# Bank order at head borders, late stores of four normed units, and gains spread by TensorE in a two-layer mLSTM and gMLP trunk

### What does this kernel compute?

```python
for i in range(DEPTH):                      # DEPTH = 2
    if i % 2 == 0:
        xn = rmsnorm(h, mlstm_norm_g[j]); h = h + mlstm_layer(xn, ...)
    else:
        xn = rmsnorm(h, gmlp_norm_g[j]);  h = h + gmlp_layer(xn, ...)
return rmsnorm(h, final_norm_g)
# mlstm_layer: p = xn @ w_in (2048 -> 16400), columns q|k|v|o|z|gates; q, k through a causal conv of 4 and SiLU;
#   8 heads of (256, 512): chunked matrix memory; y = norm(cell * sigmoid(o)) * head_g * silu(z); y @ w_out
# gmlp_layer: p = xn @ w_in (2048 -> 12288), columns u|v|z; v normed, mixed in chunks of 128; u*sv*silu(z) @ w_out
```

### Which lines change?

Four things. (1) From the second head on, the `acc` ring starts with the three PJ banks, the next in turn first, and then PN, PK0, PK1. (2) The normed rows of the first four units of the prefix go to buffers of their own (in columns of `xe` that are filled later), and their stores are issued after the scales of units 6 to 9. (3) The gains of the first norm are loaded as one row of 8 KB, and TensorE spreads it over the partitions with four matmuls against ones; ScalarE and VectorE copy two banks each. (4) In the second layer's output projection the row sum is placed one add later, and the final scale one step later, save for the last group of the last pass.

```diff
+    def head(self, n):
+        a = self.turn["pj"] % 3
+        self.ring["acc"] = ["PJ%d" % ((a + k) % 3) for k in range(3)] + ["PN", "PK0", "PK1"]
+        self.turn["acc"] = 0
+        self.turn["pj"] = a + n % 6
...
+LATE = 4
+def xn_place(i):
+    return 3 + i if i < LATE else i % 3
...
+    def gain_row(self, c):
+        self.o.now("gain", c)
+        for k, bank in enumerate(("PJ0", "PJ1", "PJ2", "PN")):
+            self.banks.take(bank, ("gb", c, k))
+            self.o.now("gb", c, k)
...
         def n3(i):
             o.now("scale", "pf", i)
-            o.now("xnstore", i)
+            if i >= LATE:
+                o.now("xnstore", i)
+            if 6 <= i < 6 + LATE:
+                o.now("xnstore", i - 6)
...
         self.load_chunk()
         self.load_chunk()
+        self.gain_row("pf")
         n1(0)
-        o.now("gain", "pf")
         o.now("ident")
...
         for h in range(H):
             o.now("hg", p, h)
+            if h:
+                banks.head(n)
...
             if l:
-                o.now("rsum", p, l, s)
-                for half in range(2 if p == len(self.passes) - 1 and s == n - 1 else 1):
-                    o.later(2, lambda half=half: o.now("final", p, s, half))
+                last = p == len(self.passes) - 1
+                alone = last and s in groups_of(n)[-1]
+                if alone:
+                    o.now("rsum", p, l, s)
+                else:
+                    o.later(1.9, lambda: o.now("rsum", p, l, s))
+                for half in range(2 if last and s == n - 1 else 1):
+                    o.later(2 if alone else 3, lambda half=half: o.now("final", p, s, half))
                 return
...
+                           [xe[:, 4 * i:4 * i + 4, PAD:PAD + 512] for i in range(LATE)])
...
+            elif kind == "gb":
+                _, c, k = ev
+                pe.wait_ge(dve_done, ("ones",))
+                pe.wait_ge(gain_in, ("gain", c))
+                P = opened(ev)
+                te.matmul(P[:, :], lhsT=M.onesf[0:1, :], rhs=norms[c].gbc[0:1, k * 512:(k + 1) * 512], start=True,
+                          stop=True).then_inc(*mm_done.tells(ev))
...
-                ts.dma_start(out=norms[c].gbc, in_=src).then_inc(*gain_in.tells(("gain", c)))
+                k = 1 if c in ("pf", "fr") else 128
+                ts.dma_start(out=norms[c].gbc[0:k, :], in_=src[0:k, :]).then_inc(*gain_in.tells(("gain", c)))
```

More of the change, by code:

```diff
@@ L563, in first_rows @@
         self.load_chunk()
+        self.gain_row("fr")
         n1(0)
-        o.now("gain", "fr")
         o.now("ident")
@@ L914, with __init__, xn, chunk @@
 class Norm:
-    def __init__(self, rows, xnb, gbc, junk, src):
-        self.rows, self.xnb, self.gbc, self.junk, self.src = rows, xnb, gbc, junk, src
+    def __init__(self, rows, xnb, gbc, junk, src, late=()):
+        self.rows, self.xnb, self.gbc, self.junk, self.src, self.late = rows, xnb, gbc, junk, src, late
+    def xn(self, i):
+        return self.late[i] if i < len(self.late) else self.xnb[i % len(self.xnb)]
+    def chunk(self, i, k):
+        x = self.xn(i)
+        return x[:, k // 4, k % 4 * 128:k % 4 * 128 + 128] if i < len(self.late) else x[:, k * 128:(k + 1) * 128]
+    def over(self, i, t):
+        return t.rearrange("p (a b) -> p a b", b=512) if i < len(self.late) else t
+    def old(self, i):
+        j = i - len(self.xnb)
+        return j if j >= len(self.late) else None
 class Dram:
@@ L953, in __init__ @@
         many = {"w_in": NW, "xr_in": 5, "xr_out": 5, "row_in": NM, "h_out": 4, "row_out": NM, "c_in": 2, "c_out": 2, "cst_out": 2,
-                "xn_out": 3, "xn_in": UNITS, "pf_in": 5, "fr_in": 4, "en_in": 2, "ne_in": 3, "gain_in": 1, "hg_in": 1,
+                "xn_out": 3 + LATE, "xn_in": UNITS, "pf_in": 5, "fr_in": 4, "en_in": 2, "ne_in": 3, "gain_in": 1, "hg_in": 1,
                 "ws_in": 1, "bs_in": 1, "consts_in": 1, "ident_in": 1, "wg_in": 1, "y_in": 3, "x_in": 4}
@@ L1001, in emit @@
         norms["pf"] = Norm(rows, xnb, gbc, M.w[4][:, 0:4, :].rearrange("p a b -> p (a b)"),
-                           lambda i: Dm.xp[plan.pf_unit[i] * 128:(plan.pf_unit[i] + 1) * 128, :])
+                           lambda i: Dm.xp[plan.pf_unit[i] * 128:(plan.pf_unit[i] + 1) * 128, :],
+                           [xe[:, 4 * i:4 * i + 4, PAD:PAD + 512] for i in range(LATE)])
         xnl, xne = view(M.R1, 0, [nl, 2048], BF16), view(M.R4, 0, [ne, 2048], BF16)
@@ L1129, in tensor_program @@
                 nrm = norms[c]
-                x = nrm.xnb[i % len(nrm.xnb)]
                 pe.wait_ge(dve_done, ("ident",))
@@ L1136, in tensor_program @@
                         k = half * 8 + j
-                        ins = te.transpose(out=pt[:, j, :], in_=x[:, k * 128:(k + 1) * 128], identity=M.ident[:])
+                        ins = te.transpose(out=pt[:, j, :], in_=nrm.chunk(i, k), identity=M.ident[:])
                     ins.then_inc(*mm_done.tells(("T", c, i, half)))
+            elif kind == "gb":
[5 more added lines that the diff above has]
+                          stop=True).then_inc(*mm_done.tells(ev))
             elif kind == "gates":
@@ L1368, in scalar_program @@
             kind = ev[0]
-            if kind == "sq":
+            if kind == "gb":
+                _, c, k = ev
+                if k % 2 == 0:
+                    use = uses[ev]
+                    act.wait_ge(mm_done, use.filled)
+                    ta.activation(out=norms[c].gbc[:, k * 512:(k + 1) * 512], in_=M.bank[use.bank][:, :],
+                                  func=AF.Copy).then_inc(*empties(use, act_done, ("gbo", c, k)))
+            elif kind == "sq":
                 _, c, i = ev
-                nrm, nx = norms[c], len(norms[c].xnb)
-                junk = nrm.xnb[i % nx] if nrm.junk is None or (c == "pf" and i >= 10) else nrm.junk
+                nrm, old = norms[c], norms[c].old(i)
+                junk = nrm.xn(i) if nrm.junk is None or (c == "pf" and i >= 10) else nrm.junk
                 act.wait_ge(landed(c, i), ("row", c, i))
@@ L1375, in scalar_program @@
                     after_square(("sq", c, i))
-                elif i >= nx:
-                    if plan.by_dma(c, i - nx):
-                        act.wait_ge(turned(c, i - nx), ("turn", c, i - nx))
+                elif old is not None:
+                    if plan.by_dma(c, old):
+                        act.wait_ge(turned(c, old), ("turn", c, old))
                     else:
-                        act.wait_ge(mm_done, ("T", c, i - nx, 1))
+                        act.wait_ge(mm_done, ("T", c, old, 1))
                     if c == "pf":
-                        act.wait_ge(xn_out[i % 3], ("xn", i - 3))
+                        act.wait_ge(xn_out[xn_place(old)], ("xn", old))
                 ta.activation(out=junk, in_=nrm.rows[plan.slot_of[c, i]], func=AF.Square, scale=D ** -0.5,
@@ L1389, in scalar_program @@
                 act.wait_ge(mm_done, use.filled)
+                if c == "pf" and plan.pf_unit[i] < LATE:
+                    for k in (0, 1):
+                        act.wait_ge(xn_out[xn_place(k)], ("xn", k))
                 ta.activation(out=xdst(c, i, 0), in_=pt, func=AF.Copy).then_inc(
@@ L1633, in vector_program @@
             kind = ev[0]
-            if kind == "ident":
+            if kind == "gb":
+                _, c, k = ev
+                if k % 2:
+                    use = uses[ev]
+                    dve.wait_ge(mm_done, use.filled)
+                    tv.tensor_copy(out=norms[c].gbc[:, k * 512:(k + 1) * 512], in_=M.bank[use.bank][:, :]).then_inc(
+                        *empties(use, dve_done, ("gbo", c, k)))
+            elif kind == "ident":
                 dve.wait_ge(ident_in, ("ident",))
@@ L1642, in vector_program @@
                 nrm = norms[c]
[L1643 to L1647, removed]
+                old = nrm.old(i)
+                if c in ("pf", "fr"):
+                    dve.wait_ge(act_done, ("gbo", c, 2))
+                    dve.wait_ge(dve_done, ("gbo", c, 3))
+                else:
+                    dve.wait_ge(gain_in, ("gain", c))
+                if old is not None:
+                    if plan.by_dma(c, old):
+                        dve.wait_ge(turned(c, old), ("turn", c, old))
                     else:
-                        dve.wait_ge(mm_done, ("T", c, i - nx, 1))
+                        dve.wait_ge(mm_done, ("T", c, old, 1))
                     if c == "pf":
-                        dve.wait_ge(xn_out[i % 3], ("xn", i - 3))
+                        dve.wait_ge(xn_out[xn_place(old)], ("xn", old))
                 dve.wait_ge(pool_done, ("rs", c, i))
                 row = nrm.rows[i % 4 if c[0] == "nb" else plan.slot_of[c, i]]
-                tv.scalar_tensor_tensor(out=nrm.xnb[i % nx], in0=row, scalar=smn(c, i, 2), in1=nrm.gbc, op0=ALU.mult,
-                                        op1=ALU.mult).then_inc(*dve_done.tells(("scale", c, i)))
```

(13 more changed lines are left out.)

### What did one profiled run look like?

The page is one execution under the profiler, slowest core; times in us unless marked ns, Lnnn a source line. Parts: engine busy times, 40 slices in busy tenths (PEclk is TensorE's granted clock), DMA queues, the critical chain, the costliest instruction groups (busy, mean ns, idle before and its releaser), DMA issues.

```text
span 4678.1 us, 67985 instructions; the slowest of 8 cores (4605.8 to 4678.1 us)
## 1 busy us (share of the span) xinstructions
PE 4567.2 (98%) x25460; PEld 2322.3 (50%) x25460; DVE 1628.0 (35%) x2967; ACT 1465.6 (31%) x3285; POOL 634.4 (14%) x843
## 2 busy tenths in 40 slices
PE   5899999999999999999999999999999999999998
PEld 3564445555555544444444445555555444455543
DVE  4771033334434421103444224444334211044322
ACT  4651033333333321442222113444333214322211
POOL 1000012211111111100000022112121111000001
PEclk8999999999999999999999999999999999999999
DMA  8665375566667568654555997776676786564688
GB/s 211 130 113 100 70 159 74 83 90 91 91 86 93 77 139 180 124 82 74 73 73 72 221 251 126 97 105 95 97 88 88 136 184 119 90 91 75 88 146 219
DMA packets 502413, 537.88 MB, mean 115 GB/s; under 512 B 86464, under 2 KB 447296, under 8 KB 495296
## 3 DMA queue, kind: packets, MB, share of 16 engines
q0 software_dynamic: 368144, 335.63, 51.2%
q1 hardware_dynamic: 116512, 166.09, 13.1%
q10 hardware_dynamic: 17424, 31.73, 2.0%
HBM read 791.01 MB, written 60.56 MB: 182 GB/s over the span
## 4 chain that ended last, share of the span: by engine, by line
PE 92%; DMA 4%; DVE 1%; issue 1%; ACT 1%; SPq 0%; POOL 0%; DVEq 0%; ACTq 0%; POOLq 0%
PE ps_PJ L1242 22%; PE ps_PJ L1340 18%; PE ps_PJ L1316 8%; PE ps_PK L1316 5%; PE ps_PJ L1325 4%; PE ps_PJ L1232 4%; PE ps_PJ L1177 3%; PE ps_PK L1232 3%; PE ps_PK L1325 3%; PE ps_PK L1242 3%; PE ps_PJ L1199 2%; PE ps_PN L1316 2%; PE ps_PN L1232 2%; PE ps_PN L1242 2%; PE ps_PN L1325 2%; PE ps_PK L1199 1%
## 5 line engine op out<-in xcount | busy, mean ns | idle before, releaser
L1242 PE MATMUL ps_PJ<-sb_w,sb_xnT 128*128 128x512 bf16 x4784 | 1074.4, 379 | 1.1 <-ACT sb_scr L1505 1.1
L1340 PE MATMUL ps_PJ<-sb_xnT,sb_w 128*128 128x512 bf16 (+1 forms) x4096 | 850.3, 366 | 0.0
L1242 PEld LDWEIGHTS ps_PJ<-sb_w,sb_xnT 128*128 128x128 bf16 x4784 | 462.5, 98 | 534.9 <-issue 1.5
L1340 PEld LDWEIGHTS ps_PJ<-sb_xnT,sb_w 128*128 128x128 bf16 x4096 | 395.5, 98 | 402.4
L1942 POOL DMA_DIRECT2D sb_w<-w_in x288 | 256.7, 897 | 2327.4 <-PE ps_PJ L1340 332.8
L1316 PE MATMUL ps_PJ<-sb_w,sb_YT 128*128 128x512 bf16 x1984 | 447.0, 379 | 2.3 <-DMA sb_w<-w_out 1.6
L1717 DVE SCALAR_TENSOR_TENSOR sb_scr<-ps_PJ,sb_convw,sb_scr 128x384 f32<-128x384 f32 (+1 forms) x504 | 283.3, 566 | 112.2 <-ACT sb_scr L1450 73.4
L1316 PEld LDWEIGHTS ps_PJ<-sb_w,sb_YT 128*128 128x128 bf16 x1984 | 193.5, 98 | 234.2 <-issue 3.2
L1316 PE MATMUL ps_PK<-sb_w,sb_YT 128*128 128x512 bf16 x1280 | 291.3, 379 | 0.7 <-DMA sb_w<-w_out 0.7
L1232 PE MATMUL ps_PJ<-sb_xnT,sb_w 128*128 128x256 bf16 (+2 forms) x1536 | 216.3, 301 | 12.0 <-DMA sb_w<-w_in 11.5
L1325 PE MATMUL ps_PJ<-sb_w,sb_xnT 128*128 128x512 bf16 x944 | 207.3, 379 | 0.0
(11 more groups left out here) (253 smaller groups left out, 5525.8 us busy)
## 6 DMA issues: line engine op xcount, KB each, us to landing
sb_w<-w_in POOLq DMA_DIRECT2D x224, 1024.0 KB, 13.8
sb_w<-w_out POOLq DMA_DIRECT2D x64, 1024.0 KB, 15.7
sb_w<-w_in POOLq DMA_DIRECT2D x64, 512.0 KB, 12.0
h_scr<-sb_scr ACTq DMA_DIRECT2D x105, 256.0 KB, 6.3
sb_scr<-h_scr SPq DMA_DIRECT2D x28, 768.0 KB, 11.6
sb_YT<-xp SPq DMA_DIRECT2D x16, 1024.0 KB, 11.3
sb_scr<-xm SPq DMA_DIRECT2D x60, 256.0 KB, 6.4
sb_scr<-h_scr SPq DMA_DIRECT2D x58, 256.0 KB, 8.3
```

The source lines that it names most:

```text
L1242: ins = te.matmul(P[:, :], lhsT=S[p].x(kc, s), rhs=ws[kc // 8][:, kc % 8, :], start=(kc == 0), stop=(kc == KC - 1))
L1340: ins = te.matmul(P[:, 0:m * 128], lhsT=ws[kc // 8][:, kc % 8, dc * 128:(dc + 1) * 128], rhs=S[p].x(kc, u0, m), start=(kc == 0), stop=(kc ...
```

### What were the times without the change?

| | |
|---|---|
| time, median of 3 runs | 4684.48 us (4676.89 to 4689.02) |
| the profiled execution | 4682.23 us, span of its slowest core (core 1) 4678.1 us |
| spans of the even cores | 4605.8 to 4618.5 us |
| spans of the odd cores | 4669.9 to 4678.1 us |
| TensorE busy, core 1 | 4567.2 us (98%) |
| VectorE, ScalarE, GpSimd busy | 1628.0, 1465.6, 634.4 us |
| TensorE busy in the first 15 us, and in 15 to 42 us | 0.32 us, 8.10 us |

### What was expected?

TensorE was taken to bound the kernel, with only its idle time on the late-ending odd cores to be won. Start 6, borders 9 and row sums 0 made 15 us: 4684.5 - 15 = 4669.5 us, predicted 4669, range 4655 to 4683.

### What happened to the run time?

The edit hardly moved the run time (-0.36%).

The changed kernel takes 4666.48 us (median of 7 runs, from 4660.21), the kernel before 4679.02 us beside it (median of 7, from 4676.89): ratio 0.9964, 95% interval 0.9953 to 0.9975, so 12 to 22 us faster. The predicted time was 4669 us. By the ratio the change takes off 0.36%, or 16.8 us.

A forecast was written before the change was run, and what follows sets the result against it.

The forecast's parts named there:

- The start: Before the prefix's first projection: with fewer bytes queued, weights land sooner and TensorE starts earlier, taken at 6 us.
- The sum by DMA time: First 42 us: 2.5 MB of 7.11 MB leave the full DMA stretch, worth 7.2 us of DMA time.
- The stores: Normed-row stores return between 60 and 100 us, DMA at 0.98; chain mostly VectorE and ScalarE, so little given back.
- The borders: Head borders: query and key projection waits 7.6 us and 3.2 us for banks; new order saves 9 of 10.8 us.
- The row sums: Second projection: later row sums take a wait out of VectorE where TensorE doesn't wait, 0 us.
- The way to be slower: From 60 to 100 us stores collide, TensorE's clock stays low: 12 us lost against 7 gained, about 4690 us; slower 0.05.

### Why was the prediction right, and where it was not?

**The outcome.** Forecast were 15 us less (4669 us) by two parts: weights that land sooner at the start, and no waits at head borders. Measured are 4666.5 us, ratio 0.9964, which is 16.8 us less. That the time itself came within 3 us is in part luck: the sum started from 4684.5 us, and the kernel before, measured again beside the changed one, took 4679.0 us. Those two parts are the main cause: the kernel with both but with the old place of the row sums ends its odd cores 17.3 us (± 3.3) sooner, against 19.4 us (± 3.4) for the whole change on another chip. They share about evenly: with the borders and the row sums alone the odd cores end 8.6 us (± 2.4) sooner, and the new first norm takes another 10.8 us (± 3.5) off.

**The start, taken at 6 us: right, a little small.** The sum by DMA time said 7.2 us. The prefix's key projection starts at 33.4 us in the mean of 18 cores instead of 40.9 us, 7.5 us sooner, and the next stage of the prefix starts as much sooner: nothing is given back there. The four matmuls that spread the gains are hidden, as the prediction had it: on core 1 the first square starts 2.7 us later (at 10.51 us instead of 7.79), the second 6.0 us sooner (12.59 instead of 18.59), and the last wait before the projection is still one for weights. The split between the parts was not as the bytes say: with the gain row alone the projection started 4.5 us sooner, with the stores 3.0 us more. Taking bytes off the queue of SyncE sped up weights that GpSimd issued: the two loads took 25.8 us from issue to landing (core 3) instead of 32.7 (core 1). The Trainium skill, "DMA: Bandwidth & Descriptors", section "Issuing engines are not separate DMA queues", says that DMAs of all issuing engines run on the same 16 DMA engines and interleave. The trace agrees, with these 6.9 us.

**The stores, expected to cost little when they come back: right.** Between 60 and 100 us the DMA share is 0.89 where it was 0.97, and the clock 0.75 where it was 0.71 (core 3).

**The borders, taken at 9 of 10.8 us: the term was mis-sized twice.** From the first v projection to the output projection the first pass takes 4.4 us less and the second 11.4 us less, 15.8 us in place of 9. TensorE's idle time in these two stretches fell from 12.4 to 0.2 us on core 1; the 10.8 us of the prediction were two rows of it. The rest went because a wait can cost more than its length. The last border of the second pass, kernel before, core 1, TensorE's timeline:

```profile
3566.93 4.26 PE L1232 MATMUL ps_PN<-sb_xnT,sb_w 128*128 128x384 bf16 x16 [3.36 <-DVE sb_YT L1815]
3571.02 5.37 PE L1232 MATMUL ps_PK<-sb_xnT,sb_w 128*128 128x384 bf16 x32
```

and its granted clock (the third number from the end):

```profile
3563.50:3567.00 3.50, 0.14 (x5) 0.11 (x2) 2.71 (x6) 0.12 (x1) 2.94 (x3) 0.94 0.10 11
3567.00:3571.00 4.00, 4.00 (x16) 1.99 (x16) 0.23 (x1) 0.00 (x0) 0.00 (x0) 0.62 1.07 109
3571.00:3575.00 4.00, 4.00 (x27) 2.42 (x25) 2.40 (x4) 2.55 (x9) 0.74 (x2) 1.00 1.19 133
```

The same border in the changed kernel, core 1 (L1290 is the q and k projection there):

```profile
3528.16 0.16 PE L1342 MATMUL ps_PS<-sb_onesb,sb_scr 128*128 128x1 bf16 x1
3528.18 7.96 PE L1290 MATMUL ps_PJ<-sb_xnT,sb_w 128*128 128x384 bf16 x48
3535.98 2.76 PE L1290 MATMUL ps_PN<-sb_xnT,sb_w 128*128 128x384 bf16 x16
```

Before, 16 matmuls on PN took 4.26 us behind a wait of 3.36 us, with the clock at 0.62, part of the stretch at the level of 1.2 GHz and part at that of 2.4; the same 16 take 2.76 us in the changed kernel, where nothing waits. That is 1.5 us on top of the 3.4 us of wait. Not every such wait costs it: at the first border of the same pass on the same core TensorE waited 3.25 us, the clock stayed at 1.00, and the 16 matmuls took 2.76 us. The rest of the difference was not traced. The second error has the other sign: the prediction let the gain reach the end undiminished. The ring of banks now stands elsewhere when the later stages start, and four of them take 2.2 us more together, among them 1.1 us before the first output projection's second bank (VectorE had not drained PN) and 1.2 us at the start of the gMLP's u projection in the second pass, behind ScalarE. And with the borders alone the odd cores ended only 7.6 us (± 4.0) sooner.

**The row sums, taken at 0 us: this step failed.** It said that a wait taken out of VectorE is worth nothing where TensorE doesn't wait. TensorE doesn't wait there, but it waits behind it: at the first head of the second pass, for weights, 9.1 us in the mean of 20 odd cores with the old place and 5.7 us in that of 16 with the new one. With the row sums alone the wait is 5.0 us and the odd cores end 3.1 us (± 2.7) sooner. In the whole change the gain is less clear: other waits for weights in the same output projection vary by more, and with them the mean falls only from 10.9 to 9.3 us. GpSimd's queue does not look like the path: with the changed kernel's same weight load held back until 16.8 us before the projection's end, the wait was 6.1 and 3.8 us on the two cores read. With the old place VectorE needs 4.03 us for a row, with the new one about 3, and the last store of finished rows and the first reload behind it come 1.9 us earlier. That they so get out of the weights' way is argued, not shown.

**The way to be slower, at 5%: did not come.** It feared that the stores collide with rows and weights between 60 and 100 us; neither the DMA share nor the clock got worse there. Its price set 7 us for the banks against a loss of 12 us, where the sum itself had 9 us for them and 6 us for the start.

**What stays open.** The stages of an odd core show 24.5 us; the cores' ends came 24.6 us sooner in the first set of runs and 19.4 us (± 3.4) on another chip. Run alone, borders, first norm and row sums gave 7.6, 4.3 and 3.1 us. What differs between the traces is how long TensorE waits for weights in and behind the last output projection of the first pass, from 4 to 20 us by core. It varies from core to core within one execution. Why, and whether an earlier odd core meets its neighbour's transfers differently, wasn't tried.

### What carries over to other kernels?

Look for what an engine's order delays later on, not only for who waits at the place itself: VectorE's lost microsecond per row was free where it stood, and without it TensorE waited 3 us less for weights one stage later. Size a short wait of TensorE by the clock behind it as well, and let the next stage open on the banks that were drained longest. Where loads that gate the start share the DMA engines with transfers that nobody needs yet, move or shrink those; but on a kernel that ends with its slowest core, read the gain from all the cores, as DMA waits of several microseconds come and go between them.

### What did the runs show of the hardware beyond that?

An addition of 128x1 on GpSimd took 0.18 us by itself (at 2752.75 us on core 1 of the kernel with the row sums put back) and 2.20 us (at 2762.71 us) while VectorE scaled a 128x2048 row (2.35 us, from 2762.51 us). The Trainium skill, "SBUF — State Buffer", section "SBUF: two separate sides", says that the two engines share a port pair, and that where VectorE's operation has two inputs in SBUF and GpSimd's reads SBUF, the one that starts first holds the pair for its whole instruction while the other blocks. The scaling has two such inputs, the row and the gains, and the trace agrees: the addition ended as the scaling did, within 0.1 us.

Starting earlier is not ending earlier. The kernel with the gain row alone starts its projection 4.5 us sooner in the mean of its four odd cores and ends at a ratio of 1.0002 to the kernel before.
